# First modulation of a fused transformer block taken by feature blocks, interleaved with the first four weight tiles

### Which function is being tuned?

```python
mod = jax.nn.silu(c) @ w_ada[l] + b_ada[l]                  # 1024 -> 6 * 1024
shift1, scale1, gate1, shift2, scale2, gate2 = jnp.split(mod, 6, axis=-1)
h = rms_norm(x, norm1_w[l]) * (1.0 + scale1) + shift1
proj = h @ w_in[l]
q, k, v, xBC, z, dt_raw, gates = jnp.split(proj, offsets, axis=-1)
# ssd_mixer: xBC is convolved over the tokens, then silu; xs, B and C are its parts
dt = softplus(dt_raw + dt_bias); A = -exp(A_log)            # 2 directions x 32 heads
y = ssd_chunked(xs * dt, dt * A, B, C) in both directions; y = rms_norm((y + D * xs) * silu(z))
g_attn = sigmoid(gates[..., :1024]); ...                    # "ga" tiles are blocks of this gate
```

### What was edited?

The weights of the first modulation are laid out by output feature: piece k holds shift and scale of feature block k, over all 8 input blocks. The weights of dt, B, C and xs of pair 0 are laid out by input block: slab k holds input block k of all four. Slabs and pieces are loaded in turn. For each k the modulation of one block is summed, turned and applied, the products of dt with that block follow, and products of B, C and xs are put between; those not yet done (29 of 72) come behind the turning of dt. The squares of the stream get eight buffers in place of two. The first gate tile `ga 0` moves from the scan's pair 0 to the opening, and so does the order of ScalarE's and VectorE's work around it: z's gate is ahead of xs's silu, and in pair 0 the B copy and the next xs's convolution come later than before. VectorE now makes the full modulated block in a buffer of its own before it takes the low part.

```diff
-EARLY_IN_SCAN = {0: (0,), 2: (1,), PAIRS - 1: (2, 3)}
+FIRST = (("dt",), ("B", 0), ("C", 0), ("xs", 0))
+EARLY_IN_OPENING = (0,)
+EARLY_IN_SCAN = {2: (1,), PAIRS - 1: (2, 3)}
...
-    tile(("dt",), KT)
-    tile(("B", 0), KT)
-    tile(("C", 0), KT)
-    tile(("xs", 0), KT)
+    for j, name in enumerate(FIRST):
+        tiles[name] = (len(tiles), (KT - 1) * BPS + j, 1)
+    for k in range(KT):
+        order.append((("first", k), BPS))
+    at = KT * BPS
     tile(("z", 0), KT)
+    for m in EARLY_IN_OPENING:
+        tile(("ga", m), KT)
     for i in range(PAIRS):
...
-            for p in range(KT):
-                sp.dma_start(piece[p][:, :, :], d["ada"][p].rearrange("p (k n) -> p k n", k=2)).then_inc(ada_in[p], 16)
-                if p == KT // 2:
-                    sp.dma_start(raw[0][:, :], d["ws"][0]).then_inc(w_in[0], 16)
-            for s in range(1, RAW_RING):
-                sp.dma_start(raw[s][:, :], d["ws"][s]).then_inc(w_in[s], 16)
-            sp.dma_start(tbc[:, :], d["tb"].partition_broadcast(P)).then_inc(s_rates, 16)
+            for k in range(KT):
+                if k >= RAW_RING:
+                    sp.wait_ge(lo_done, k - RAW_RING + 1)
+                sp.dma_start(raw[k % RAW_RING][:, :], d["ws"][k]).then_inc(w_in[k % RAW_RING], 16)
+                sp.dma_start(piece[k][:, :, :], d["ada"][k].rearrange("p (k n) -> p k n", k=KT)).then_inc(ada_in[k], 16)
+                if k == KT // 2:
+                    sp.dma_start(tbc[:, :], d["tb"].partition_broadcast(P)).then_inc(s_rates, 16)
             whole = (RAW_OF[slab_of(("sp", *PAIRS_OF_HIDDEN[0], 0))] + RAW_RING) // RAW_RING * RAW_RING
-            with sp.Fori(RAW_RING, whole, RAW_RING) as s0:
+            with sp.Fori(KT, whole, RAW_RING) as s0:
...
-            def fold_low(n):
-                b = n % RING
-                halves = [buf[:, :].rearrange("p (k two f) -> p k two f", two=2, f=FOLDED) for buf in (raw[n % RAW_RING], whi[b])]
+            def first_low(n):
+                b, full = n % RING, raw[n % RAW_RING]
                 pool.wait_ge(hi_done, n + 1)
-                nc.gpsimd.tensor_tensor(halves[1][:, :, 1, :], halves[0][:, :, 1, :], r32(halves[1][:, :, 0, :]), ALU.subtract)\
+                nc.gpsimd.tensor_tensor(whi[b][:, FOLDED:P], full[:, FOLDED:P], r32(whi[b][:, 0:FOLDED]), ALU.subtract)
+                nc.gpsimd.tensor_tensor(wlo[b][:, P:SLAB], full[:, P:SLAB], r32(whi[b][:, P:SLAB]), ALU.subtract)\
...
+            A(small[:, 81:82], eps, ACT.Sqrt)
             for k in range(KT):
                 if k % (KT // 2) == 0:
                     act.wait_ge(s_x[k // (KT // 2)], 16)
-                square("n1", k, xF[:, k, :])
+                A(x_squares[k][:, :], xF[:, k, :], ACT.Square).then_inc(sq_ready, 1)
+            hi_upto(0)
             root("n1", 1.0 / D_MODEL)
-            def keep_mod_rows(n):
-                act.wait_ge(mod_sum, n + 1)
-                if n == 0:
-                    ins = A(scale_rows, SCALE_ROWS[:, 0:ROW_W], ACT.Copy)
-                else:
-                    if n == 3:
-                        act.wait_ge(mod_turned, 1)
-                    ins = A(shift_rows[n - 1], SHIFT_ROWS[(n - 1) % 2][:, 0:P], ACT.Copy)
-                ins.then_inc(mod_kept, 1)
-            keep_mod_rows(0)
-            for q in range(N_PARTS):
-                keep_mod_rows(q + 1)
-                if q == 0:
-                    hi_upto(0)
-                act.wait_ge(mod1_ready, q + 2)
-                for k in range(q * PART_KT, (q + 1) * PART_KT):
-                    act.wait_ge(nfull, k + 1)
-                    A(aH[:, k, :], xF[:, k, :], ACT.Identity, bias=modc[:, k:k + 1]).then_inc(hiA, 1)
-                if q + 2 == N_PARTS:
-                    hi_upto(1)
-            hi_upto(3)
+            for k in range(KT):
+                hi_upto(k)
+                act.wait_ge(mod_sum, k + 1)
+                A(mod_rows, MOD_ROWS[:, 0:2 * P], ACT.Copy).then_inc(mod_kept, 1)
+                act.wait_ge(mod1_ready, k + 1)
+                act.wait_ge(nfull, k + 1)
+                A(aH[:, k, :], xF[:, k, :], ACT.Identity, scale=gain1[:, k:k + 1], bias=modc[:, k:k + 1]).then_inc(hiA, 1)
...
+            hi_upto(slab_of(("xs", 1)))
+            act.wait_ge(dt_floor, 1)
+            A(lnT[:, :, :], lnT[:, :, :], ACT.Ln).then_inc(ln_ready, 1)
+            act.wait_ge(cs_done, 1)
+            A(csF, PST[0:R2, :], ACT.Copy).then_inc(cs_sb, 1)
+            act.wait_ge(cs_sb, 1)
+            act.dma_start(d["cs"], csF).then_inc(cs_dram, 16)
+            A(decB[:, :, :], STF[:, 0:NCH * R2], ACT.Exp).then_inc(decb, 1)
+            conv_act(("B", 0))
             act.wait_ge(cs_dram, 16)
             load_cs(0)
             first_tap(("xs", 0))
+            conv_act(("C", 0))
+            act.wait_ge(tot_e, 1)
+            A(wS[:, :, :], dtw[:, :, :], ACT.Exp).then_inc(wdec, 1)
+            z_act(0)
+            hi_upto(slab_of(("xs", 1)) + 1)
             conv_act(("xs", 0))
-            z_act(0)
+            gate_early(("ga", 0))
+            hi_upto(slab_of(("z", 1)) + 1)
...
+                def keep_b():
                     act.wait_ge(bt_done, g + 1)
                     A(BT[:, :, :], STB[:, :], ACT.Copy).then_inc(bt_ev, 1)
+                if i and i % PPG == 0:
+                    keep_b()
                 act.wait_ge(csb_in, 16 * (i + 1))
                 if i:
                     act.wait_ge(y_done, i)
                 A(Ex[:, :, :], csB[:, :, :], ACT.Exp).then_inc(e_ready, 1)
-                if between(i):
+                if i:
                     hi_upto(slab_of(between(i)[0]) + AHEAD)
-                if i == 0:
+                else:
                     act.wait_ge(lncs_ready, 1)
                 for r in range(4):
                     h = (r // 2) * N_SSD + 2 * i + r % 2
@@ -915,6 +920,9 @@
                         ins = A(Dm[:, r, w], csB[:, r, w], ACT.Identity, bias=lnCs[:, c, h:h + 1])
                     if r % 2:
                         ins.then_inc(raw_exp, 1)
+                if i == 0:
+                    keep_b()
+                    hi_upto(slab_of(between(i)[0]) + AHEAD)
...
-            def scale_piece(p):
-                pe.wait_ge(ada_in[p], 16)
-                for kk in range(2):
-                    k = 2 * p + kk
-                    for j in range(ROW_GROUPS):
-                        r = slice(j * P // ROW_GROUPS, (j + 1) * P // ROW_GROUPS)
-                        ins = mm(SCALE_ROWS[r, 0:ROW_W], csl[:, k:k + 1].broadcast_to([P, P // ROW_GROUPS]),
-                                 piece[p][:, kk, j * ROW_W:(j + 1) * ROW_W], start=(k == 0), stop=(k == KT - 1))
-                if p == KT // 2 - 1:
-                    ins.then_inc(mod_sum, 1)
-            def shift_part(q):
-                p = KT // 2 + q
-                pe.wait_ge(ada_in[p], 16)
-                if q >= 2:
-                    pe.wait_ge(mod_kept, q)
-                part = piece[p][:, :, :].rearrange("p h (k n) -> p (h k) n", n=PART_W)
+            def sum_piece(k):
+                pe.wait_ge(ada_in[k], 16)
+                if k:
+                    pe.wait_ge(mod_kept, k)
+                per = KT // SUM_GROUPS
+                for kk in range(per):
+                    for g in range(SUM_GROUPS):
+                        r, kb = slice(g * P // SUM_GROUPS, (g + 1) * P // SUM_GROUPS), g * per + kk
+                        ins = mm(MOD_ROWS[r, 0:2 * P], csl[:, kb:kb + 1].broadcast_to([P, P // SUM_GROUPS]),
+                                 piece[k][:, kb, :], start=(kk == 0), stop=(kk == per - 1))
+                ins.then_inc(mod_sum, 1)
...
+            def turn_piece(k):
+                pe.wait_ge(mod_kept, k + 1)
+                if k:
+                    pe.wait_ge(mod1_ready, k)
+                for half in range(2):
+                    ins = mm(MOD_COLS[:, 2 * k + half:2 * k + half + 1], mod_rows[:, half * P:(half + 1) * P], pick[:, :],
+                             start=True, stop=True)
+                ins.then_inc(mod_turned, 1)
+            def step_sizes(k):
+                b, last = k % RING, k + 1 == KT
+                pe.wait_ge(lo_done, k + 1)
+                pe.wait_ge(hiA, k + 1)
+                mm(gb(("dt",))[:, :], whi[b][:, 0:P], in_a(k), start=(k == 0), stop=False)
+                pe.wait_ge(rdyA, k + 1)
+                ins = mm(gb(("dt",))[:, :], whi[b][:, 0:P], in_a_lo(k), start=False, stop=last)
+                if last:
+                    ins.then_inc(gemm_done, 1)
+            def first_products():
                 for k in range(KT):
-                    for j in range(PART_KT):
-                        r = slice(j * P // PART_KT, (j + 1) * P // PART_KT)
-                        ins = mm(SHIFT_ROWS[q % 2][r, 0:P], csl[:, k:k + 1].broadcast_to([P, P // PART_KT]),
-                                 part[:, k, j * P:(j + 1) * P], start=(k == 0), stop=(k == KT - 1))
-                ins.then_inc(mod_sum, 1)
-            def turn_scale():
```

(195 more changed lines are left out.)

81 lines of the change are left out of this document (42 added, 39 removed).

### What does the profiler show before the change?

The page is one execution under the profiler, slowest core; times in us unless marked ns, Lnnn a source line. Parts: engine busy times, 40 slices in busy tenths (PEclk is TensorE's granted clock), DMA queues, the critical chain, the costliest instruction groups (busy, mean ns, idle before and its releaser), DMA issues.

```text
span 1564.1 us, 23063 instructions
## 1 busy us (share of the span) xinstructions
PE 1534.6 (98%) x7983; PEld 1238.5 (79%) x7983; DVE 1142.1 (73%) x1588; ACT 835.0 (53%) x1552; POOL 909.6 (58%) x644
## 2 busy tenths in 40 slices
PE   7999999999999999999999999999999999999998
PEld 4788888888878756687777888888888888888887
DVE  3798888888729888488459888778768895567542
ACT  3676766756734587423344444444558665454442
POOL 0556666666745776555846767777753467532314
PEclk8999999999999999999999999999999999999999
DMA  8444334434332310177622333333423334322212
GB/s 320 125 128 129 114 116 142 122 108 135 106 96 68 83 32 1 71 246 249 216 67 78 99 92 105 108 109 108 114 82 81 95 104 119 91 65 68 67 41 82
DMA packets 77484, 171.34 MB, mean 110 GB/s; under 512 B 8320, under 2 KB 10752, under 8 KB 73920
## 3 DMA queue, kind: packets, MB, share of 16 engines
q1 hardware_dynamic: 70064, 133.09, 29.0%
q10 hardware_dynamic: 7312, 36.83, 6.7%
HBM read 167.67 MB, written 2.23 MB: 109 GB/s over the span
## 4 chain that ended last, share of the span: by engine, by line
PE 68%; DVE 12%; issue 8%; POOL 5%; DMA 1%; ACT 1%; ACTq 0%; POOLq 0%; DVEq 0%; SPq 0%
PE bank L1401 8%; PE bank L1403 8%; PE bank L1419 8%; PE bank L1402 8%; PE bank L1422 8%; PE bank L1420 8%; PE bank L1864 5%; POOL w_lo L716 4%; PE bank L1866 3%; DVE ada_acc L2150 2%; DVE rstd L2449 2%; PE bank L1757 1%; PE bank L2016 1%; PE bank L1695 1%; DMA w_raw<-ws 1%
## 5 line engine op out<-in xcount | busy, mean ns | idle before, releaser
L716 POOL TENSOR_TENSOR w_lo<-w_raw,w_hi 128x512 fp32r<-128x512 f32 x442 | 648.7, 1492 | 405.0 <-ACT w_hi L775 404.6
L775 ACT ACTIVATE w_hi<-w_raw 128x512 fp32r<-128x512 f32 x444 | 260.2, 624 | 124.2 <-DMA w_raw<-ws 102.4
L1401 PE MATMUL bank<-a_hi_and_lo,w_hi 128*128 128x512 f32 (+1 forms) x808 | 319.0, 395 | 2.4 <-ACT gates_early L840 1.2
L1403 PE MATMUL bank<-a_hi_and_lo,w_lo 128*128 128x512 f32 (+1 forms) x808 | 311.8, 386 | 0.0
L1402 PE MATMUL bank<-a_hi_and_lo,w_hi 128*128 128x512 f32 (+1 forms) x808 | 311.4, 385 | 0.0
L1419 PE MATMUL bank<-b_hi,w_hi 128*128 128x512 f32 x536 | 210.2, 392 | 2.3 <-ACT tmp L1119 1.3
L1422 PE MATMUL bank<-b_lo,w_hi 128*128 128x512 f32 x536 | 209.3, 390 | 0.0
L1420 PE MATMUL bank<-b_hi,w_lo 128*128 128x512 f32 x536 | 209.0, 390 | 0.0
L1401 PEld LDWEIGHTS bank<-a_hi_and_lo,w_hi 128*128 128x128 f32 x808 | 151.9, 188 | 37.0 <-issue 4.4
L1402 PEld LDWEIGHTS bank<-a_hi_and_lo,w_hi 128*128 128x128 f32 x808 | 152.0, 188 | 31.1 <-issue 1.9
L1403 PEld LDWEIGHTS bank<-a_hi_and_lo,w_lo 128*128 128x128 f32 x808 | 151.7, 188 | 31.2
(11 more groups left out here) (441 smaller groups left out, 3182.7 us busy)
## 6 DMA issues: line engine op xcount, KB each, us to landing
w_raw<-ws SPq DMA_DIRECT2D x457, 256.0 KB, 2.7
cs_rows<-cs_scratch ACTq DMA_DIRECT2D x16, 1024.0 KB, 5.1
ada_piece<-ada ACTq DMA_DIRECT2D x16, 1024.0 KB, 5.7
ada_piece<-ada SPq DMA_DIRECT2D x8, 1024.0 KB, 17.2
x_stream<-x SPq DMA_DIRECT2D x2, 1024.0 KB, 8.9
x_stream<-x ACTq DMA_DIRECT2D x1, 2048.0 KB, 7.9
out<-x_stream SPq DMA_DIRECT2D x4, 256.0 KB, 2.8
out<-x_stream SPq DMA_DIRECT2D x8, 128.0 KB, 1.8
```

The source lines that it names most:

```text
L716: nc.gpsimd.tensor_tensor(wlo[b][:, :], full[:, :], r32(whi[b][:, :]), ALU.subtract)\
L775: A(whi[n % RING][:, :], full[:, :], ACT.Copy).then_inc(hi_done, 1)
L1401: mm(out, lh, rh, start=first, stop=False)
L1403: return mm(out, ll, rh, start=False, stop=last)
```

### How fast was the old version?

| | |
|---|---|
| time, median of 3 runs | 1561.62 us (1561.5 to 1563.06) |
| span of the profiled execution | 1564.1 us |
| its mean granted TensorE clock, as a share of full speed | 0.995 |
| busy share PE, DVE, ACT, POOL | 98%, 73%, 53%, 58% |
| PE busy, 40 slices of the span, tenths | first slice 7, slices 2 to 39 9, last 8 |
| DMA busy in the first slice (0 to 39 us) | 8 tenths, 320 GB/s |

### Did it help?

The kernel now needs 0.51% more time.

The changed kernel takes 1569.01 us (1567.79 to 1573.03, 4 runs) beside 1562.07 us for the kernel before on the same chip: a ratio of 1.0051, 95% interval 1.0037 to 1.0065. By the medians it is slower by 6.9 us.

The account below looks back on a forecast made before the run. Behind the turning of dt, VectorE was taken as the limit. A later x_feat (+2 us) and pair 0's gain (-3.5) gave -1.5 us on 1561.62: predicted 1560.0 us, 8 in 10 between 1555.0 and 1566.0.

Parts of the forecast that it names:

- what the change removes: In the opening, eight square buffers and less work ahead of the roots bring the norm's rows from 23.62 to about 19 us.
- The round: In the opening, each modulation block's loop over three engines takes 3.3 us; seven from 20 put the last turn at 43 us.
- Its own way to a slower kernel: In the opening, rounds take 4 us, dt is turned 5 us later still, kernel at 1565 us; slower had chance 0.24.
- Dt's delay: At the end of the opening, dt is turned at 47 to 48 us instead of 44.35, some 3 us later.
- VectorE's chain takes back some of it: Between dt and x_feat, VectorE's small waits (1.5, 0.5) fill, so x_feat comes only 1.5 to 2 us later, near 71.5.
- Pair 0 gives back 3 to 4 us: In the scan's pair 0, moving out the gate tile (5.5 us) shrinks VectorE's waits; about 3 to 4 us come back.

### Why was the prediction wrong?

The forecast was 1560.0 us, slightly faster; the kernel became slower by 6.9 us, to 1569.01. (dt are the step sizes, "turned" is transposed on TensorE, x_feat is xs behind its convolution and silu, and pairs 0 and 1 are the scan's first two pairs of heads.)

**The main cause.** The change turns dt, the head of VectorE's long chain to x_feat, about 9.7 us later, because its products now trail eight serial rounds that are also filled with the products of B, C and xs. VectorE starts the step-size chain at 51.11 us; in a profile of the kernel before that agrees with its timed runs it starts at 41.43. From there the delay runs on: x_feat +7.7 us (73.20 for 65.48), the start of pair 1 +7.5 us (97.36 for 89.83), the span +6.5 us (1567.0 for 1560.5), the median time +6.9 us. Turning dt 5.2 us later in the kernel before, without the change's rounds, cost 5.8 us (ratio 1.0038, 1.0025 to 1.0051), a stretch at half clock behind TensorE's longer wait for x_feat included. Taking 0.3 us out of each round of the changed kernel, by one swap of order on TensorE, brought dt and x_feat 2.6 us forward, and the ratio fell from 1.0051 to 1.0023 (1.0015 to 1.0032).

One round of the changed kernel in its chain of waits (start, duration, what) shows why it is long:

```profile
24.52 0.35 PE bank L1559 x4
24.89 0.23 DVE small L2207
...
25.22 0.56 DVE tmp L2215
25.80 0.69 DVE x_stream L2201
26.48 0.61 DVE a_hi_and_lo L2220
...
27.14 0.50 PE bank L1571
27.64 0.23 PE bank L1584
27.88 0.23 PE bank L1587
28.11 0.35 PE bank L1559 x4
```

It is turn, column, full block, next block's normalisation, low block, dt product, two products of the other tiles, next turn: 3.59 us from 24.52 to 28.11. VectorE is busy for 2.12 us of a round and waits 1.40 us for the turn. TensorE's records cover 3.54 of the 3.59 us, so its own work in a round is hardly shorter than the chain: with the turn moved ahead of the dt product they cover all of a round of 3.28 us. What then sets the round is the products put into it: with three of the five filling products taken out as well, it took 2.68 us. No round of the changed kernel waited for a piece's DMA. The next turn needs nothing of this block's dt product: the order on TensorE put it behind. The kernel before summed two blocks of the shift at a time and took 2.7 to 3.3 us a step there (turns at 27.12, 30.37, 33.37 and 36.04 us), some 1.5 us a block.

**The step that failed first: what the change removes.** The prediction took the rows of the norm from 23.62 us to about 19 by more buffers for the squares and less work ahead, and booked 4.6 us as a gain. They came at 19.42, as forecast, but it was no gain: in a second profile of the kernel before they stand at 19.79. In the first, the clock fell to half at 14 us, within TensorE's wait of 3.42 us for a piece, and stayed there for 10.2 us; its rows of windows say so (PE, PEld, DVE, ACT and POOL busy, then the clock).

```profile
10.00:20.00 10.00, 6.58 (x37) 3.58 (x36) 4.84 (x7) 6.10 (x9) 0.00 (x0) 0.70 1.01 424
20.00:30.00 10.00, 10.00 (x94) 5.51 (x96) 1.70 (x5) 0.65 (x2) 0.00 (x0) 0.79 1.01 415
```

In the second profile the wait was 3.00 us and both windows stand at 1.00. The hint was there to be read: the first profile's span of 1564.1 us was longer than the slowest run timed with it, 1563.06. The baseline of the whole sum was 4.1 us too late. Counted to the start of pair 1, the forecast was 1.5 us earlier and the result 7.5 later: of these 9.0 us, 4.1 are this baseline, 1.6 the rest of x_feat's delay, which comes from the rounds, and 3.3 the time that pair 0 did not give back.

**The round.** Estimated at 3.3 us, it took 3.59 in most rounds (25.5 us for seven turns, where the sum had 23). The links as measured are the turn 0.37 us, the columns 0.33, the full block 0.58, the normalisation 0.68, the low block 0.66, the dt product 0.50 and two filling products 0.47. The prediction listed them but gave no size for most, so which one it had too short stays open. Its own way to a slower kernel, rounds of 4 us, had the right direction and too large a round.

**Dt's delay.** Forecast at 3 us, it was 9.7: 3 as forecast, 4.1 from the baseline, and some 2.6 from the rounds and their later start (20.56 for 20 us).

**VectorE's chain takes back some of it.** This held. The forecast was that VectorE's small waits between the step sizes and x_feat would fill and return 1.5 to 2 us. These waits (0.39, 1.48 and 0.49 us before) were gone, and of 9.7 us 7.7 arrived at x_feat.

**Pair 0 gives back 3 to 4 us.** This step failed too: the forecast was that with the gate tile moved out of pair 0 VectorE's waits of 1.64 and 2.73 us there would shrink and VectorE would remain the limit. Pair 0 gave back 0.2 us: x_feat came 7.7 us late and pair 1 started 7.5 us late. The gate tile was indeed out of the way, and the two waits were gone. But the next xs tile still stands behind x_feat on TensorE, so VectorE waited 6.14 us for the states. Its convolution of that tile, 3.9 us, which had stood ahead of the states in the kernel before, now came last, and the silu and two waits on ScalarE (0.74 and 0.83 us) followed it in series. TensorE's wait of 3.34 us for x_feat was followed by a stretch at half clock (0.83 as the mean of 70 to 80 us); with 20 unused products in that wait the clock stayed full there and pair 1 started 1.8 us earlier, at a ratio of 1.0031 (1.0019 to 1.0042), which overlaps the changed kernel's interval. How much of the missing 3.3 us is the new order and how much the half clock was not measured apart: no run puts the order of pair 0 back alone.

**What stays open.** With rounds of 2.68 us dt came 4.1 us earlier than in the changed kernel, yet x_feat only 0.2, since ScalarE and the cumulated sums waited for the products that had been put off; the ratio was 1.0028 (1.0017 to 1.0039). Its loss of 3.9 us in place of 6.9 is therefore not explained by an earlier x_feat; in its profile 1.2 us were gained in pair 1, where the clock stayed full and the changed kernel's did not. How far rounds like these can be brought below the old opening, with ScalarE's order fitted to them, was not tried. The worth of the moved gate tile lies within the intervals (1.0052 with it put back into pair 0, 1.0051 with it moved). The changed kernel's profile also has a half-clock stretch near 440 us that the other profiles lack, worth 1.5 us there and part of the 6.5 us between the spans; whether the timed runs have it isn't known.

### What carries over to other kernels?

When a loop feeds the head of a long chain on another engine, count the loop's period along its chain of waits, link by link, and beside it the work that the filling adds; the longer of the two is the period. Issue what the next turn of the loop needs ahead of what only this one needs. Filling that is put off holds its buffers for longer, so look at what waits for them before it is moved: here 4.1 us gained at dt became 0.2 us at x_feat. Moving TensorE's work forward is worth little while a chain on VectorE sets the end. Before differences of a few microseconds are booked from a profile, hold its span against the timed runs and its clock row against full: a baseline that ran at half clock makes a gain of what is none.

### What did the runs show of the hardware?

The same kernel with the same opening ran a stretch of 10.2 us at half clock (1.2 in place of 2.4 GHz) that began within a wait of 3.42 us on TensorE, and none with a wait of 3.00 us in its second profile; everything behind it moved by some 4.1 us, 0.3 of which is the piece's later arrival (15.10 for 14.83 us). In the changed kernel and the runs made from it or with dt turned later, waits of 2.6 to 9.8 us ahead of x_feat came with a mean granted clock of 0.66 to 0.83 over 70 to 80 us, and with the wait filled by unused products it stood at 1.00. The length of the wait did not settle it: behind 2.25 us ahead of pair 1 the changed kernel had 0.83 over 90 to 100 us, and with the short rounds 1.00 behind 2.26 us. The Trainium skill, page "TensorE: Matmul & The Clock Gate", section "What's actually happening", says that the clock is set by how busy the engine has been recently and that the slow part at a kernel's start varies from run to run. The stretch here did not stand at the start, where the clock reads 1.00 over the first 10 us, but behind a wait at 14 us; it varied in the same way, 10.2 us in one profile and none in the other. One stretch of 3.4 us, near 440 us in the changed kernel, followed a group of one-column products and a wait of 0.47 us only, where the kernel before has the same group and wait and kept its clock.
